# Four units of seven products in each output pair of the first MLP, and sums to x later in the second pair

### What does this kernel compute?

```python
for l in range(DEPTH):                       # first block; DEPTH = 1
    ...                                      # mixing part: x = x + merged @ w_out[l]
    h = rms_norm(x, norm_mlp_g[l]) @ w_mlp_up[l]             # 256x2048 @ 2048x8192
    x = x + jnp.square(jax.nn.relu(h)) @ w_mlp_down[l]       # 256x8192 @ 8192x2048
return second_block(x, ...)
```

### What was edited?

In the three quarters done in pairs, unit 3 joins units 2, 4 and 5 as a seven-product unit. A fourth operand sum is made ahead of each quarter, with a fourth pair of buffers for its parts. In a quarter's second pair, the sums of the first pair are added to x after unit 6 where they were added after unit 3. The sums for the branch part are called through a table of steps.

```diff
-FIRST_SEVEN, QUARTERS = (2, 4, 5), 3
+FIRST_SEVEN, QUARTERS = (2, 3, 4, 5), 3
...
-                [at(f"ad_hi{k}", kb, [P, 4, P], F32R) for k, kb in enumerate((c1, c1 + 2, c1 + 32))]]
+                [at(f"ad_hi{k}", kb, [P, 4, P], F32R) for k, kb in enumerate((c1, c1 + 2, c1 + 32, c0 + 4.25))]]
...
-                [at(f"ad_lo{k}", kb, [P, 4, P], F32R) for k, kb in enumerate((c1 + 4, c1 + 6, c1 + 34))]]
+                [at(f"ad_lo{k}", kb, [P, 4, P], F32R) for k, kb in enumerate((c1 + 4, c1 + 6, c1 + 34, c1 + 40))]]
...
-        FIRST_STEPS = ((2, 2), (3, 1), (3, 2))
+        BRANCH_STEPS, BRANCH_LOWS = (47, 48, 50), (48, 49, 51)
+        FIRST_STEPS = ((2, 2), (2, 3), (3, 1), (3, 2))
+        FIRST_LOWS = ((2, 3), (3, 0), (3, 2), (3, 3))
...
-            return [x for x, (d, k) in enumerate(FIRST_STEPS) if (d, k + 1) == (c, j)]
+            return [x for x, step in enumerate(FIRST_LOWS) if step == (c, j)]
...
+            def branch_sums(s):
+
+                if s in BRANCH_LOWS:
+                    n = BRANCH_LOWS.index(s)
+                    operand_low(1, BRANCH_ORDER[n], n)
+                if s in BRANCH_STEPS:
+                    n = BRANCH_STEPS.index(s)
+                    if n == 0:
+                        dve.wait_ge(pv_done, 3)
+                    operand_sums(1, BRANCH_SEVEN[BRANCH_ORDER[n]], n, 0)
...
-                        if p.chunk[1] and v == 3:
+                        if p.chunk[1] and v == 6:
                             dve.wait_ge(read_dve, read_first(p))
                             sums_to_x(PAIRS1[p.n - 1])
```

More of the change, by code:

```diff
@@ L1238, in _ @@
                     side(g * UN + j)
-                    if g == G_GATE0 + NB and j in (0, 1, 3):
-                        n = (0, 1, 3).index(j)
+                    if g * UN + j in BRANCH_LOWS:
+                        n = BRANCH_LOWS.index(g * UN + j)
                         sums_high(1, BRANCH_ORDER[n], n)
@@ L2416, in _ @@
                     side(g * UN + j)
[L2417 to L2421, removed]
+                    branch_sums(g * UN + j)
             dve_g = G_GATE0 + NB
@@ L2427, in _ @@
                     branch_part(0, j - 1, R_GATE0 + NB + j - 1, dve_g * UN + j)
[L2428 to L2432, removed]
+                branch_sums(dve_g * UN + j)
             def merged_lo(c):
```

### What does the profiler show before the change?

The page is one execution under the profiler, slowest core; times in us unless marked ns, Lnnn a source line. Parts: engine busy times, 40 slices in busy tenths (PEclk is TensorE's granted clock), DMA queues, the critical chain, the costliest instruction groups (busy, mean ns, idle before and its releaser), DMA issues.

```text
span 2435.4 us, 28949 instructions
## 1 busy us (share of the span) xinstructions
PE 2426.8 (100%) x11614; PEld 2029.4 (83%) x11614; DVE 1900.6 (78%) x1798; ACT 1264.5 (52%) x1309; POOL 66.1 (3%) x67
## 2 busy tenths in 40 slices
PE   9999999999999999999999999999999999999999
PEld 8888888888888888888888888788888888888887
DVE  5775598888656795886875658886899989889897
ACT  5545445545444543544543448875655455545553
POOL 0410000000000000000000000000200000000000
PEclk9999999999999999999999999999999999999999
DMA  8555465666655665665665555545565665556654
GB/s 255 173 184 179 156 200 198 205 193 207 237 181 187 195 203 190 198 199 190 196 201 190 205 185 181 157 138 173 173 199 199 197 201 193 205 195 202 202 196 156
DMA packets 233908, 467.19 MB, mean 192 GB/s; under 512 B 14192, under 2 KB 25984, under 8 KB 233390
## 3 DMA queue, kind: packets, MB, share of 16 engines
q1 hardware_dynamic: 232222, 460.09, 58.0%
q10 hardware_dynamic: 1552, 5.25, 0.6%
HBM read 463.20 MB, written 2.10 MB: 191 GB/s over the span
## 4 chain that ended last, share of the span: by engine, by line
PE 97%; DVE 2%; ACT 0%; issue 0%; POOL 0%; DMA 0%; POOLq 0%; ACTq 0%; DVEq 0%
PE acc L1756 11%; PE acc L1752 11%; PE acc L1753 11%; PE acc L465 10%; PE acc L474 10%; PE acc L467 10%; PE acc L494 5%; PE acc L500 3%; PE tp L494 2%; PE sd L494 2%; PE acc L1808 2%; PE acc L1809 2%; PE acc L1812 2%; PE tp L1808 1%; PE sd L1812 1%; PE sd L1809 1%
## 5 line engine op out<-in xcount | busy, mean ns | idle before, releaser
L450 DVE TENSOR_TENSOR wlo<-raw,whi 128x2048 fp32r<-128x2048 f32 (+1 forms) x361 | 813.1, 2264 | 191.6 <-ACT whi L441 189.8
L441 ACT ACTIVATE whi<-raw 128x2048 fp32r<-128x2048 f32 (+1 forms) x361 | 674.5, 1884 | 253.3 <-PE acc L1756 78.3
L465 PE MATMUL acc<-whi,opA_hi 128*128 128x512 f32 x768 | 305.4, 398 | 0.0
L467 PE MATMUL acc<-whi,opA_lo 128*128 128x512 f32 x768 | 300.0, 391 | 0.0
L1752 PE MATMUL acc<-whi,opA_hi 128*128 128x512 f32 x744 | 289.8, 389 | 0.0
L1753 PE MATMUL acc<-whi,opA_lo 128*128 128x512 f32 x744 | 289.5, 389 | 0.0
L1756 PE MATMUL acc<-wlo,opA_hi 128*128 128x512 f32 x744 | 201.4, 389 | 0.1
L474 PE MATMUL acc<-wlo,opA_hi 128*128 128x512 f32 x768 | 192.6, 392 | 0.2 <-DVE wlo L450 0.2
L1019 ACT ACTIVATE whi<-raw 128x1536 fp32r<-128x1536 f32 x79 | 117.5, 1487 | 122.8 <-PE acc L1756 107.2
L2287 DVE TENSOR_TENSOR t_low<-t_sum,t_hi 128x2048 fp32r<-128x2048 f32 x79 | 180.5, 2284 | 0.0
L1752 PE MATMUL acc<-whi,opB 128*128 128x512 f32 x448 | 175.2, 391 | 0.0
(11 more groups left out here) (431 smaller groups left out, 4075.5 us busy)
## 6 DMA issues: line engine op xcount, KB each, us to landing
raw<-in_w_in SPq DMA_DIRECT2D x66, 1024.0 KB, 5.4
raw<-in_w_mlp_up SPq DMA_DIRECT2D x64, 1024.0 KB, 5.2
raw<-in_w_mlp_down SPq DMA_DIRECT2D x64, 1024.0 KB, 5.0
raw<-in_w_in SPq DMA_DIRECT2D x120, 512.0 KB, 4.5
raw<-in_w_gate SPq DMA_DIRECT2D x88, 512.0 KB, 3.8
raw<-in_w_up SPq DMA_DIRECT2D x88, 512.0 KB, 4.8
raw<-in_w_down SPq DMA_DIRECT2D x88, 512.0 KB, 4.6
raw<-in_w_out SPq DMA_DIRECT2D x32, 1024.0 KB, 5.0
```

Of the source, the lines that this page charges most:

```text
L441: eng.activation(whi[:, u % SPL, k, 0:cols], raw[:, u % RAW, k, 0:cols], ACT.Copy).then_inc(hi_split, share(k))
L450: eng.tensor_tensor(wlo[:, u % RAW, k, 0:cols], raw[:, u % RAW, k, 0:cols], whi[:, u % SPL, k, 0:cols].bitcast(F32), ALU.subtract).then_in ...
L465: eng.matmul(acc[:, pair, m, 0:cols], hi[:, kt + i, m * P:(m + 1) * P], whi[:, s, i, 0:cols], start=first and i == 0, stop=False)
L467: eng.matmul(acc[:, pair, m, 0:cols], lo[:, kt + i, m * P:(m + 1) * P], whi[:, s, i, 0:cols], start=False, stop=False)
```

### How long did it take before?

| what | value |
| --- | --- |
| profiled execution | 2437.17 us, span 2435.4 us |
| TensorE (PE) | 2426.8 us busy, 100% of the span |
| VectorE (DVE) | 1900.6 us busy, 78% |
| ScalarE (ACT) | 1264.5 us busy, 52% |
| chain that ended last | PE 97%, DVE 2% |
| low part of a plain unit, DVE line 450 | 361 times, 2264 ns on average |
| low part of four sums, DVE line 2287 | 79 times, 2284 ns on average |

### Did it help?

Change in run time: +0.51%.

The changed kernel takes 2449.65 us (median of 4 runs, 2448.84 to 2449.82) against 2437.14 us before: 12.5 us slower, ratio 1.0051 with a 95% interval of 1.0036 to 1.0067. The profiled execution has a span of 2447.1 us, 11.7 more than before. 2448.0 was forecast.

What follows compares the result with a forecast made beforehand. TensorE was taken to set the end, with VectorE getting in its way in the pairs; 3.4 to 3.8 us a quarter, about 10.5 in three, on 2437.14 us gave 2448.0 us, range 2444.5 to 2451.0.

Steps and rivals of the forecast that it cites:

- The saving: TensorE, three products fewer in each of six pairs: 18 x 0.227 = 4.1 us, all on the path if nothing interferes.
- The first pairs: First pair of each quarter: TensorE waits 4.2 us for lows, spread over units 3 to 5, net +3.6 us.
- The second pairs: Second pair of each quarter: a wait of 0.5 us for unit 5's lows, net -0.2 to +0.2 us.
- the later sums to x: Second pair, VectorE: four sums of 0.75 us now come after unit 6, which gives 3.0 us back.
- The operand sum, the buffers and the rewritten branch steps: Operand sum ahead of each quarter falls into VectorE's idle time; branch part only rewritten in the same order.
- A quarter: Both pairs of one quarter together: 3.4 to 3.8 us slower; three quarters about 10.5 us.
- VectorE's added work: Each pair: unit 3 holds VectorE 6.59 us instead of one 2.26 us subtraction, a gain of 4.3 us of work.
- the spare time of unit 5's lows: Second pair: lows end at 891.17 and are wanted at 892.7, slack 1.5 us.

### Why was the prediction right?

**The cause.** A unit done with seven products saves TensorE three products, 0.68 us, and costs VectorE four sums and a second lot of lows: it holds VectorE 6.59 us where a plain unit holds it 2.20. Units 2 to 5 in a row ask 4 x 6.59 = 26.4 us of VectorE while TensorE needs 4 x 4.76 = 19.0. In the first pair of each quarter VectorE can't get ahead, because it first has to finish the hidden chunk that TensorE has just made: it waits 4.05 us for that chunk and starts unit 2's sums only 6.64 us into the pair, against 3.07 in the second pair. So TensorE waits for low parts in units 3, 4 and 5. That is the whole loss: with unit 3's low parts left out, TensorE's 21 products and all else kept, the kernel fell from 2449.65 back to 2437.08 us (2436.59 before), and with the low parts of units 3 and 4 left out it fell to 2432.48 us (2436.78 before beside it).

**The saving: 18 products of 0.227 us, 4.1 us.** Right. It can't be seen in the changed kernel, where the waits eat it; with low parts left out in two units a kernel 4.3 us faster than before shows it.

**The first pairs: net +3.6 us each.** Measured in the first quarter: 45.32 - 41.51 = +3.81. The forecast took a wait of 4.2 us from three rows: unit 5's own lows were ready 0.76 us before TensorE read them, they would come 4.3 later, and TensorE 0.68 earlier. The trace after shows 3.81 + 0.68 = 4.49 us lost.

**The second pairs: about even, -0.2 to +0.2 us.** Measured +0.30 us, just beyond. A kernel with the fourth unit in the second pairs only took 2437.49 us against 2436.59, which is within the noise. It was right that the later sums to x pay for the unit there: with the sums put back after unit 3 the kernel took 2457.62 us, 8.0 more than the changed kernel.

**The operand sum, the buffers and the rewritten branch steps: free.** With all of these and unit 3 plain the kernel took 2436.55 us against 2436.59. The stage that holds the added operand sum lasted 89.24 us before and after.

**What was mis-sized.** A quarter was to cost 3.4 to 3.8 us, 10.5 in three; it cost 4.1, 12.3 in three. What counts is the last wait of a row, at unit 5. The first low products of units 3, 4 and 5 start 6.58 us apart (840.62, 847.20, 853.78), which is VectorE's time per unit, so what TensorE loses behind the waits at units 3 and 4 only shortens the next wait.

In the first pair 4.49 us were lost and 4.2 were forecast. Some 0.08 us of the rest is VectorE's added work: 6.58 less 2.20 is 4.38, and the forecast had 4.3, with the mean duration of a plain subtraction (2.26) in place of the distance between two starts. Another 0.06 passes between the end of the lows (853.72) and the product that reads them (853.78). The last 0.13 goes behind the wait, where products start 0.33 and then some 0.23 to 0.24 us apart: unit 5 lasts 6.54 us, from 850.77 to 857.31, which is 4.76 for its products, 1.65 for the gap and 0.13.

In the second pair 0.30 + 0.68 = 0.98 us were lost and 0.5 were forecast. The same two small terms are 0.05 and 0.18 there. The rest is three terms that were each off by about 0.1 the same way: the added work as above; the spare time of unit 5's lows, 1.4 us and not 1.5, as TensorE had read them at 892.57 and not at 892.7; and the sums to x, which held VectorE 2.89 us (877.22 to 880.11) and not 3.0. The two rows of before:

```profile
880.11 1.23 DVE L2270 TENSOR_TENSOR t_sum<-raw 128x1024 f32<-128x1024 f32 x1
```
```profile
892.57 0.39 PE L1812 MATMUL acc<-wlo,opA_hi 128*128 128x512 f32 x1
```

**Not seen beforehand.** The block sums have two buffers. With unit 3's low parts left out, VectorE in the second pair idled 3.32 us until TensorE was done with unit 2, and a wait at unit 5 stayed. In the changed kernel VectorE has no such idle time, so this bound is not what cost the 12.5 us; in the second pair it is the next one behind it.

**Busy shares and durations.** The Trainium skill, page "Perfetto Trace Analysis", section "Identifying the Most-Contended Engine", says that occupancy tells whether VectorE is the bottleneck and that matmul busy time is a poor measure of how near TensorE is to its limit. This trace agrees only stage by stage: over the whole span VectorE was at 78% before, in the first pair at 38.82 / 41.51 = 94%. TensorE counted as 100% busy in that pair before and as 41.79 / 45.32 = 92% after; the waits listed over the span, 12.6 us, fall short of the 12.3 + 4.1 = 16.4 us that were lost. The same page of the Trainium skill, section "Optimization Strategy" under "Identifying Performance Opportunities", says that the most contended engine can change between regimes of a kernel. Here it does after the change: in units 3 to 5 of each first pair VectorE sets the pace, one low part every 6.58 us.

The Trainium skill, page "VectorE: DVE Perf Modes", section "The TRN2 errata", gives 691 and 2291 ns for a float32 operation on two tensors of 512 and 2048 elements a row. The trace agrees: 692 ns for the sums of 512, 2284 for the lows of 2048. Back to back such lows start 2.20 us apart, so a chain summed from such durations comes out some 4% too long.

### What carries over to other kernels?

Before trading TensorE work for VectorE work, take VectorE's share of the stage where the trade is made, not of the span. The first pair here had 38.82 us of VectorE work in 41.51, 94%; 4.4 more make 43.2, and TensorE needs only 40.83, so the trade can't pay there. Then find, unit by unit, when the low part is ready and when it is read. At the last of the heavy units in a row, the wait is the work added (4.4 us here) plus the time by which TensorE comes earlier (0.68), less the slack (0.76). And moving other work of VectorE behind the row, as the sums to x here, was worth nearly all of its own time while TensorE waited for VectorE (2.7 of 2.95 us a quarter); with unit 3 plain the kernel with the same move took 2436.55 us against 2436.59, so there it gave nothing.

### What did the runs show of the hardware?

A wait of TensorE costs its own unit more than the gap that is listed. At unit 3 of the first pair 0.56 us are listed and the unit takes 0.89 us longer than its products: the matmul ahead of the gap is shown as busy for 0.39 us where the step is 0.227, which hides 0.16 us, and the products behind the gap come slower for a while, 0.34 and then some 0.23 to 0.24 us apart, which makes 0.17. Behind the waits at unit 5 this second part was 0.13 and 0.18 us. The granted clock stayed at 1.00 (2.4 GHz) through repeated waits of up to 1.5 us in the changed kernel, and of up to 1.7 us with the sums put back after unit 3.
